# Two transformer blocks on one core: expert rows gathered one expert earlier, slot numbers made on chip, gate and up weights in one 2 MB transfer each

## The chip, the core and the metric

The kernel runs on one core of one Trainium2 chip. Its engines are TensorE (PE in the profile, with its weight loads as PEld), VectorE (DVE), ScalarE (ACT), GpSimd (POOL) and SyncE (SP), and 16 DMA engines move data between HBM and the on-chip memory. The metric is the device time of one execution in microseconds (us). The kernel before takes 3532.02 us, the median of three runs (3513.89, 3532.02, 3539.25).

## What is computed

The input is 512 tokens of 1024 numbers. The first block runs two layers (feed-forward, attention mix, feed-forward); the second block runs one layer of attention and then a mixture of 16 experts. The change touches only the experts and the routing ahead of them:

```python
def hierarchical_moe(h, rg_w, rg_b, re_w, re_b, w_gate, w_up, w_down):
    ...
    g_top_p, g_top_i = lax.top_k(g_probs, 1)              # one of 4 groups
    ...
    e_top_v, e_top_i = lax.top_k(e_logits, TOP_K)         # two of its 4 experts
    w_top = jax.nn.softmax(e_top_v, axis=-1) * g_top_p
    ...
    for e in range(N_EXPERTS):
        hid = jax.nn.silu(t @ w_gate[e]) * (t @ w_up[e])
        out = out + combine[:, e:e + 1] * (hid @ w_down[e])
```

The weights of an expert are gate and up of 1024 x 512 and down of 512 x 1024, all float32, so 2 MB each and 6 MB for an expert.

## The kernel before, in words

Each engine has one instruction stream, written out by hand, and semaphores tie the streams together. Everything up to the router (some 3067 us) is untouched by the change but for a few columns of the constant table.

**Routing.** DVE finds the two experts of each token (`route`, member of expert e or not in `member`). PE sums `member` over tokens with matmuls against "ones" and "strict" (task "rank", lines 1232 to 1239, 28 instructions in the trace), which gives each token its place among the tokens of its expert, its slot. DVE turns that into row numbers `row_id` (lines 2064 to 2074) and into the number of passes (one here). POOL then writes the token numbers with 8 indirect DMAs into the table `ids_scratch` in HBM (line 2182), waits for them, and reads the table back as `slot_ids` (line 2211).

**Experts, one step each.** Rows of the tokens of expert e are gathered from `h_scratch` by an indirect DMA that POOL issues (`gather_slots`, line 2191), into one of two buffers `slot_in` (part of the tile `lora`). PE transposes them (`turn_slots`, line 1247), ACT and DVE split the result into a high and a low part (`mine_hi`, line 1574; `mine_lo`, line 2095). Weights are split in the same way: ACT copies the high half (`xg_hi`, `xu_hi`, `xd_hi`, line 1569), and the low half is a subtraction, on DVE for gate and up (`xg_lo`, `xu_lo`, line 2088) and on POOL for down (`xd_lo`, line 2199). Each 2 MB matrix is handled as two halves j = 0 and 1 of 128x2048. The low half is written over the raw weights, so a half can be loaded again only when PE has used it (`x_used`).

The streams in step n are these. **PE**: gate(n) 24 matmuls, turn_hidden(n-1), up(n) 24 matmuls, turn_slots(n+1), down(n-1) 24 matmuls. **SP**: loads gate(n+1) half by half as PE frees the halves, then up(n+1) in the same way, then down(n). **ACT**: high halves of down(n-1), tanh(n), high part of the hidden rows, high halves of gate(n+1), mine_hi(n+1), high halves of up(n+1), and then the result of down out of the accumulators (`slots_out(n-1)`, line 1586). **DVE**: low part of the hidden rows, low halves of gate(n+1), mine_lo(n+1), the hidden rows of n, low halves of up(n+1). **POOL**, for expert e: wait until slot e is transposed, gather(e+2), low halves of down(e), wait for slots_out(e), scatter the result rows to `expert_scratch` (`store_slots`, line 2203).

After the last expert SP reads the result rows back, and DVE and ACT add them to the residual stream and normalize.

Of the kernel before, what the change touches and what calls it, by code (L numbers as in the profile page):

```python
# [45 lines left out]
for _name, _n in (("ident", 128), ("ones", 128), ("negones", 128), ("negtri", 128), ("causal", 128),  # L46
# [3 lines left out]
                  ("bucket_rows", 384), ("window_row", 384), ("row_base", 16), ("tok_ids", 16)):  # L50
# [4 lines left out]
def constant_table():  # L55
# [55 lines left out]
    put("row_base", np.tile(np.arange(16), (P, 1)))  # L111
    tok = r[:, None, None] + P * np.arange(TB)[None, None, :] + np.zeros((1, 2, 1))
    put("tok_ids", np.stack([tok, tok + S * np.arange(2)[None, :, None]], axis=3).reshape(P, -1))
# [81 lines left out]
def build(nc, a, out):  # L195
    with ExitStack() as ctx:
# [57 lines left out]
        row_id = ctx.enter_context(nc.sbuf_tensor("row_id", [P, 2, TB], mybir.dt.int32))  # L254
# [4 lines left out]
        id_blank = ctx.enter_context(nc.sbuf_tensor("id_blank", [P, 2 * NX * S // P], mybir.dt.int32))  # L259
        tok_ids = ctx.enter_context(nc.sbuf_tensor("tok_ids", [P, 2, TB, 2], mybir.dt.int32))  # L260
# [42 lines left out]
        slot_in = [lora[:, 2 * q:2 * q + 2, :].rearrange("p a b -> p (a b)") for q in range(2)]  # L303
        xhid = probs[:, 0, :]
# [58 lines left out]
        ids_dram = nc.dram_tensor("ids_scratch", [S * NX, 2], mybir.dt.int32, kind="Internal").ap()  # L363
# [68 lines left out]
        row_ready = sem("row_ready")  # L432
# [4 lines left out]
        blank_ready = sem("blank_ready")  # L437
        tok_ids_ready = sem("tok_ids_ready")
        ids_filled = sem("ids_filled")
        ids_stored = sem("ids_stored")  # L440
        ids_loaded = sem("ids_loaded")
# [109 lines left out]
        def _(sp):  # L551
# [156 lines left out]
            def x_weights(t, e, n):  # L708

                for j in range(2):  # L710
# [5 lines left out]
            def x_pass(n0):  # L716
# [7 lines left out]
                x_weights("d", NX - 1, n0 + NX - 1)  # L724
# [7 lines left out]
            with sp.If(n_p > 1):  # L732
                with sp.Fori(1, n_p) as ps_:
                    n0 = sp.snap(ps_ * NX)
                    x_weights("g", 0, n0)
                    x_weights("u", 0, n0)
                    x_weights("d", 0, n0)
                    x_pass(n0)
# [83 lines left out]
        def _(pe):  # L822
# [350 lines left out]
            for n, (name, i, ld) in enumerate(SEC_T):  # L1173
# [58 lines left out]
                elif name == "rank":  # L1232

                    for b in range(TB):
                        for j in range(b + 1):
                            mm(ps[:, b * 16:(b + 1) * 16], cst("strict" if j == b else "ones"), member[:, j, :],
                               start=j == 0, stop=j == b)
                    for b in range(TB):
                        m = mm(ps[:, 64:80], cst("ones"), member[:, b, :], start=b == 0, stop=b == TB - 1)
# [36 lines left out]
            def down_x(n):  # L1276
# [971 lines left out]
```

## Time and profile before

| | |
|---|---|
| median of three runs | 3532.02 us |
| profiled execution, its own time | 3498.08 us |
| its span | 3496.4 us |
| PE busy in the span | 3220.3 us (92%) |
| DVE, ACT, POOL busy | 1978.7, 1120.9, 223.1 us |
| from routing's `member` to the first gate matmul | 3066.95 to 3102.18 us |
| the 16 expert steps, to the last scatter | 3102.18 to 3463.52 us |

The profile is of one execution. Busy time of PE is an average over stages with different limits; the change is confined to the last 430 us, so the views of that stretch matter: what each engine waits for there, and the chain of work that ended last. Times of one instruction are given in us from the start of the span.

### The profile page before, as it was taken

What the parts mean: (1) busy time and instruction counts of PE and PEld (TensorE: products, weight loads), DVE (VectorE), ACT (ScalarE), POOL (GpSimd) and SP (SyncE); (2) the same over time, 40 slices, a digit from 0 to 9 for tenths busy, and PEclk for the clock granted to TensorE, in tenths of its full rate; (3) what the DMA queues carried; (4) which work ended last, traced back from release to release, by engine and by line L of the source; (5) the groups of instructions that cost most, each with busy time, mean ns of one, the idle gap of its engine ahead of it and who ended that gap; (6) DMA issues with size and microseconds to landing.
All of it is one profiled execution on the core that took longest, in us unless ns stands there. A gap on an engine that the chain in (4) does not pass through costs nothing.

```text
span 3496.4 us, 36407 instructions
## 1 busy us (share of the span) xinstructions
PE 3220.3 (92%) x12966; PEld 2312.3 (66%) x12966; DVE 1978.7 (57%) x2598; ACT 1120.9 (32%) x1655; POOL 223.1 (6%) x80
## 2 busy tenths in 40 slices
PE   6999899998999999999899998899979999958885
PEld 4888686555488877888685554688856454346764
DVE  5777623643377777777415451677760634247774
ACT  3122321435221223122322444321220642146664
POOL 0000000000000000000000000000000000036563
PEclk9999989858999999999998679999989967979997
DMA  5232132000232313222222000222214310248884
GB/s 150 87 105 96 46 79 48 25 1 1 72 108 84 108 61 109 93 99 92 49 64 52 1 1 25 96 96 88 92 57 77 98 37 25 104 169 312 310 313 178
DMA packets 235520, 324.15 MB, mean 93 GB/s; under 512 B 56544, under 2 KB 204024, under 8 KB 222984
## 3 DMA queue, kind: packets, MB, share of 16 engines
q1 hardware_dynamic: 229896, 312.07, 27.7%
q0 software_dynamic: 4928, 8.49, 0.7%
q10 hardware_dynamic: 576, 2.10, 0.1%
q8 instruction: 63, 1.03, 0.1%
q14 instruction: 57, 0.47, 0.0%
HBM read 316.78 MB, written 14.23 MB: 95 GB/s over the span
## 4 chain that ended last, share of the span: by engine, by line
PE 80%; DMA 6%; DVE 4%; issue 3%; ACT 3%; DVEq 3%; POOL 1%; SPq 1%; ACTq 1%; POOLq 0%
PE acc L898 11%; PE score L855 9%; PE score L856 9%; PE score L857 9%; PE acc L906 7%; PE score L940 5%; PE acc L961 5%; PE acc L884 4%; PE acc L886 4%; PE acc L885 4%; DMA lora<-h_scratch,slot_ids 3%; PE turn L949 3%; PE acc L1254 2%; DMA rel_scratch<-recip_tile 1%; PE score L1254 1%
## 5 line engine op out<-in xcount | busy, mean ns | idle before, releaser
L1739 DVE SCALAR_TENSOR_TENSOR x_T<-acc,x_T 128x512 f32<-128x512 f32 x352 | 242.9, 691 | 204.6 <-PE acc L886 204.3
L855 PE MATMUL score<-h_hi,gate_hi 128*128 128x512 f32 x704 | 279.0, 396 | 34.7 <-DVE h_lo L1693 29.2
L1719 DVE RECIPROCAL recip_tile<-exp_tile 128x512 f32<-128x512 f32 x88 | 295.1, 3353 | 6.5
L856 PE MATMUL score<-h_lo,gate_hi 128*128 128x512 f32 x704 | 277.7, 394 | 0.0
L857 PE MATMUL score<-h_hi,gate_lo 128*128 128x512 f32 x704 | 277.4, 394 | 0.0
L856 PE MATMUL score<-h_lo,up_hi 128*128 128x512 f32 x704 | 273.9, 389 | 0.0
L855 PE MATMUL score<-h_hi,up_hi 128*128 128x512 f32 x704 | 273.9, 389 | 0.0
L857 PE MATMUL score<-h_hi,up_lo 128*128 128x512 f32 x704 | 273.9, 389 | 0.0
L884 PE MATMUL acc<-hid_hi,down_hi 128*128 128x512 f32 x640 | 250.9, 392 | 8.7 <-DVE x_T L1739 8.7
L886 PE MATMUL acc<-hid_hi,down_lo 128*128 128x512 f32 x640 | 250.9, 392 | 0.0
L885 PE MATMUL acc<-hid_lo,down_hi 128*128 128x512 f32 x640 | 250.6, 392 | 0.0
L2182 POOL DMA_INDIRECT ids_scratch<-tok_ids,row_id x8 | 12.4, 1550 | 3061.5 <-DVE row_id L2074 3059.4
L1339 ACT ACTIVATE up_hi<-weights 128x2048 fp32r<-128x2048 f32 x44 | 84.3, 1917 | 321.0 <-PE score L857 321.0
L940 PE MATMUL score<-arena 64*128 64x256 f32 (+7 forms) x352 | 185.3, 623 | 1.6 <-ACT vcmp L1448 0.9
L855 PEld LDWEIGHTS score<-h_hi,gate_hi 128*128 128x128 f32 x704 | 134.7, 191 | 69.2 <-DVE h_lo L1693 33.9
L1339 ACT ACTIVATE down_hi<-weights 128x2048 fp32r<-128x2048 f32 x40 | 76.7, 1917 | 321.2 <-PE acc L886 321.2
L898 PE MATMUL acc<-h_T,weights 128*128 128x512 f32 x400 | 174.8, 599 | 2.6 <-DMA weights<-in_w_in 2.6
L961 PE MATMUL acc<-probs_T,arena 128*64 128x128 f32 x832 | 171.5, 351 | 0.0
L1389 ACT ACTIVATE exp_tile<-score 128x512 f32<-128x512 f32 x88 | 47.9, 596 | 370.0 <-PE score L857 370.0
L1419 ACT ACTIVATE probs_T<-turn 128x128 f32<-128x128 f32 (+3 forms) x224 | 87.1, 389 | 241.2 <-PE turn L949 240.9
L2088 DVE TENSOR_TENSOR xg_lo<-arena,xg_hi 128x2048 fp32r<-128x2048 f32 x32 | 133.3, 4202 | 42.8 <-ACT xg_hi L1569 42.8
L1353 ACT ACTIVATE h_T<-x_T 128x512 f32<-128x512 f32 x72 | 45.4, 631 | 346.4 <-DVEq L1742 110.0
(329 smaller groups left out, 6442.7 us busy)
## 6 DMA issues: line engine op xcount, KB each, us to landing
weights<-in_ffn_w_gate SPq DMA_DIRECT2D x44, 1024.0 KB, 5.4
weights<-in_ffn_w_up SPq DMA_DIRECT2D x44, 1024.0 KB, 5.4
weights<-in_ffn_w_down SPq DMA_DIRECT2D x44, 1024.0 KB, 5.5
arena<-in_expert_w_gate SPq DMA_DIRECT2D x32, 1024.0 KB, 6.6
arena<-in_expert_w_up SPq DMA_DIRECT2D x32, 1024.0 KB, 7.2
weights<-in_expert_w_down SPq DMA_DIRECT2D x32, 1024.0 KB, 5.2
weights<-in_w_in SPq DMA_DIRECT2D x23, 1024.0 KB, 5.5
weights<-in_w_out SPq DMA_DIRECT2D x12, 1024.0 KB, 5.2
```

The source lines that it names most:

```text
L855: mm(ps, hi[:, kc, cols], h_hi[:, kc, :], start=kc == 0, stop=False, skip_group_check=True)
L856: mm(ps, hi[:, kc, cols], h_lo[:, kc, :], start=False, stop=False, skip_group_check=True)
L857: return mm(ps, lo[:, kc, cols], h_hi[:, kc, :], start=False, stop=kc == KC - 1, skip_group_check=True)
L884: mm(acc[c % 2][:, :], hi[:, j, cols], hid_hi[:, 2 * par + j, :], start=j == 0, stop=False)
L885: mm(acc[c % 2][:, :], hi[:, j, cols], hid_lo[:, 2 * par + j, :], start=False, stop=False)
L886: m = mm(acc[c % 2][:, :], lo[:, j, cols], hid_hi[:, 2 * par + j, :], start=False, stop=j == 1)
L898: m = mm(ps[0:m_cols, :], s3(s, n_k, width)[:, kc, col:col + m_cols], rhs[:, kc, :], start=kc == 0, stop=kc == n_k - 1)
L906: m = mm(ps, *((h, w) if tokens else (w, h)), start=first and j == 0, stop=last and j == 2)
L940: mm(score[n % 4][:, 0:u["w"]], u["q"], u["k"], start=True, stop=True).then_inc(s_full, 1)
L961: m = mm(acc[t % 2][u["out"], u["blk"]], v[0:w, :], probs_T[0:w, n % 2, j * P:(j + 1) * P], start=u["first"] and j == 0, stop=u["last"] an ...
L1719: V.reciprocal(rt[:, :], et[:, c, :])
L1739: V.scalar_tensor_tensor(x_T[:, c, :], acc[c % 2][:, :], 0.5, x_T[:, c, :], ALU.mult, ALU.add).then_inc(acc_free[c % 2], 1)
```

## The change

Four things change, all in and just ahead of the experts.

1. **Slot numbers.** The table in HBM and its 8 scatters, its fill and its read-back are gone. DVE makes the slot of each token (`rank`) and a one-hot row of it (`slot_onehots`, 8 instructions of 128x128); PE multiplies the one-hot rows with the token numbers (8 matmuls of 128x32), and DVE turns the sums into `slot_ids` (`slot_numbers`). The rank matmuls are 5 wide ones instead of 28 narrow ones.
2. **Gather order.** POOL gathers three experts ahead instead of two.
3. **Last down weights.** The down weights of expert 15 go into the gate buffers, which are free by then, and are split by ACT and DVE instead of ACT and POOL.
4. **One transfer.** Gate and up weights of an expert are loaded by one DMA of 2 MB each, when PE has used both halves of the previous one; ACT waits for the whole 2 MB before either half.

```diff
             def x_weights(t, e, n):
 
+                if t != "d":
+                    sp.wait_ge(x_used[t], n * 2 + 2)
+                    both = arena[:, 0 if t == "g" else 8192:8192 if t == "g" else 16384]
+                    sp.dma_start(both.rearrange("p (j w) -> p j w", j=2)[:, :, 0:XG],
+                                 x_src[t][e].rearrange("p (j c) f -> p j (c f)", j=2)).then_inc(x_loaded_w[t][0], 16)
+                    return
                 for j in range(2):
...
-                x_weights("d", NX - 1, n0 + NX - 1)
+                for j in range(2):
+                    sp.wait_ge(x_used["g"], n0 * 2 + (NX * 2 + j + 1))
+                    sp.dma_start(x_raw["g"][j].rearrange("p (c f) -> p c f", c=2),
+                                 x_src["d"][NX - 1][:, 2 * j:2 * j + 2, :]).then_inc(xe_loaded[j], 16)
...
+                pe.wait_ge(onehot_ready, ps_ + 1)
+                for j in range(2 * TB):
+                    m = mm(score[3][:, 0:2 * NX], onehot[:, j, :], id_vals[:, j, :], start=j == 0, stop=j == 2 * TB - 1)
+                m.then_inc(ids_summed, 1)
...
                 for j in range(2):
-                    act.wait_ge(x_loaded_w[t][j], n * 16 + 16)
+                    act.wait_ge(x_loaded_w[t][j if t == "d" else 0], n * 16 + 16)
                     fn(x_hi[t][j][:, :], x_raw[t][j], ACT.Copy).then_inc(x_hi_ready[t], 1)
...
+                else:
+                    for j in range(2):
+                        act.wait_ge(xe_loaded[j], last * 16 + 16)
+                        fn(x_hi["g"][j][:, :], x_raw["g"][j], ACT.Copy).then_inc(xe_hi_ready, 1)
...
-            split_x("g", 0)
+            slot_onehots(0)
+            split_x("g", 0, (0,))
+            slot_numbers(0)
+            split_x("g", 0, (1,))
             split_x("u", 0)
...
-            pool.wait_ge(row_ready, 1)
-            for k in range(2):
-                for b in range(TB):
-                    pool.indirect_dma_start(
-                        out=ids_dram, out_offset=bass.IndirectOffsetOnAxis(ap=row_id[:, k, b:b + 1], axis=0),
-                        in_=tok_ids[:, k, b, :], in_offset=None).then_inc(ids_stored, 16)
...
-                pool.wait_ge(yslot_ready, n0 + 1)
-                pool.dma_start(slot_ids.rearrange("p e t -> p (e t)"),
-                               ids_dram.rearrange("(r e) t -> r (e t)", e=NX)[bass.ds(pool.snap(ps_ * P), P), :]
-                               ).then_inc(ids_loaded, 16)
-                pool.wait_ge(ids_loaded, ps_ * 16 + 16)
+                pool.wait_ge(ids_ready, ps_ + 1)
                 pool.sem_inc(ids_held, 1)
                 gather_slots(0)
                 gather_slots(1)
+                pool.wait_ge(slot_turned, n0 + 1)
+                pool.sem_inc(ids_held, 1)
+                gather_slots(2)
                 for e in range(NX):
-                    if e + 2 < NX:
-                        pool.wait_ge(slot_turned, n0 + (e + 1))
+                    if e + 3 < NX:
+                        pool.wait_ge(slot_turned, n0 + (e + 2))
                         pool.sem_inc(ids_held, 1)
-                        gather_slots(e + 2)
-                    split_down(n0 + e)
+                        gather_slots(e + 3)
+                    if e + 1 < NX:
+                        split_down(n0 + e)
```

On DVE, from the end of the rank task to the first expert, these rows stand before:

```order
L2064 SCALAR_TENSOR_TENSOR row_of<-acc,const 128x64
L2066 TENSOR_REDUCE passes<-acc 128x1
L2069 TENSOR_TENSOR rx<-row_of,rx 128x64 x2
L2072 TENSOR_REDUCE rx<-rx 128x4 x2
L2074 CAST row_id<-rx 128x4x2
L2076 TENSOR_SCALAR passes<-passes 128x1
L2079 SCALAR_TENSOR_TENSOR passes<-passes 128x1 x2
L2082 CAST n_passes<-passes 128x1
L2088 TENSOR_TENSOR xg_lo_65<-arena,xg_hi_71 128x2048
```

and these in the changed kernel at the same place:

```order
L2104 TENSOR_REDUCE rank<-rx 128x4 x2
L2107 TENSOR_SCALAR passes<-passes 128x1
L2110 SCALAR_TENSOR_TENSOR passes<-passes 128x1 x2
L2113 CAST n_passes<-passes 128x1
L2118 TENSOR_SCALAR lora<-const,rank 128x128 x8
L2137 TENSOR_TENSOR xg_lo_65<-arena,xg_hi_71 128x2048
L2126 TENSOR_SCALAR ids_f<-score 128x32
L2128 SCALAR_TENSOR_TENSOR ids_f<-score,ids_f 128x32
L2130 CAST slot_ids<-ids_f 128x32
L2131 TENSOR_SCALAR rank<-rank 128x8
L2137 TENSOR_TENSOR xg_lo_66<-arena,xg_hi_72 128x2048
```

The one-hot rows and the slot numbers have come in around the first low half of gate(0); the row numbers for the table are gone.

On SP, in the loop over the experts, the loads of one turn before:

```order
L713 ISA [waits xg_used]
L713 DMA arena<-in_expert_w_gate 128x2048
L711 REGISTER_ALU
L713 ISA [waits xg_used]
L713 DMA arena<-in_expert_w_gate 128x2048
L713 DMA arena<-in_expert_w_up 128x2048 [waits xu_used] x2
L711 ISA
L713 ISA [waits xd_used]
L713 DMA weights<-in_expert_w_down 128x2048
```

and in the changed kernel:

```order
L714 ISA [waits xg_used]
L714 DMA arena<-in_expert_w_gate 128x2x2048
L714 DMA arena<-in_expert_w_up 128x2x2048 [waits xu_used]
L718 ISA
L720 ISA [waits xd_used]
L720 DMA weights<-in_expert_w_down 128x2048
```

Two waits and two loads for gate have become one of each, behind the second half's use, and so for up; down is as it was.

On POOL, the first expert before (`lora` is where gathered rows land, `expert_scratch` takes the results):

```order
L2211 DMA slot_ids<-ids_scratch 128x32
L2214 REGISTER_ALU
L2191 DMA lora<-h_scratch,slot_ids 128x1024 x3
L2198 ISA
L2199 ISA
L2199 TENSOR_TENSOR xd_lo_69<-weights,xd_hi_75 128x2048
L2198 REGISTER_ALU
L2199 TENSOR_TENSOR xd_lo_70<-weights,xd_hi_76 128x2048
L2224 REGISTER_ALU
L2203 DMA expert_scratch<-probs_T,slot_ids 1024x1024
```

and in the changed kernel:

```order
L2236 DMA lora<-h_scratch,slot_ids 128x1024 x2
L2259 ISA
L2236 DMA lora<-h_scratch,slot_ids 128x1024
L2264 REGISTER_ALU
L2236 DMA lora<-h_scratch,slot_ids 128x1024
L2243 ISA
L2244 ISA
L2244 TENSOR_TENSOR xd_lo_69<-weights,xd_hi_75 128x2048
L2243 REGISTER_ALU
L2244 TENSOR_TENSOR xd_lo_70<-weights,xd_hi_76 128x2048
L2248 DMA expert_scratch<-probs_T,slot_ids 1024x1024
```

One gather more stands ahead of the first split of down weights; from then on a turn has one gather, two low halves and one scatter in the same order as before, the gather being for one expert later.

## Rows read from the trace of the kernel before

**Rows 1.** The page's first line, the span.

```profile
span 3496.4 us, 36407 instructions
```

**Rows 2.** Stretch: us; PE, PEld, DVE, ACT, POOL busy (count); clock, DMA share, GB/s.

```profile
3121.80:3427.80 306.00, 268.27 (x1177) 216.74 (x1178) 231.79 (x129) 202.79 (x167) 182.60 (x54) 0.95 0.84 305
```

**Rows 3.** Waits, 3080 to 3497 us: us in total, times, longest us.

```profile
PE turn L1247 <- DMA lora<-h_scratch,slot_ids: 61.4, 14, 26.1
```

**Rows 4.** Chain that ended last, routing and first two steps: start us, us, what.

```profile
3066.95 3.42 PE acc L1236 x20
...
3074.43 2.95 POOL ids_scratch L2182
...
3093.79 4.28 DMA lora<-h_scratch,slot_ids
...
3102.18 7.36 PE score L1254 x24
...
3121.84 7.76 PE score L1254 x24
```

**Rows 5.** Timeline after the rank task: start us, us, engine, instruction, count, [idle before].

```profile
3072.10 0.22 DVE L2064 SCALAR_TENSOR_TENSOR row_of<-acc,const 128x64 f32<-128x64 f32 x1 [5.14 <-PE acc L1239]
...
3074.19 4.48 DVE L2088 TENSOR_TENSOR xg_lo<-arena,xg_hi 128x2048 fp32r<-128x2048 f32 x2
...
3077.69 1.82 POOL L2182 DMA_INDIRECT ids_scratch<-tok_ids,row_id  x1 [0.31 <-issue]
```

**Rows 6.** Timeline of one expert step from its first gate matmul.

```profile
3206.40 3.13 SPq L713 DMA_DIRECT2D weights<-in_expert_w_down  x2
...
3209.19 0.49 PE L1254 MATMUL score<-xg_hi,mine_hi 128*128 128x512 f32 x1 [0.15 <-DVE mine_lo L2095]
...
3212.36 3.06 SPq L713 DMA_DIRECT2D arena<-in_expert_w_gate  x2
...
3214.58 1.92 ACT L1569 ACTIVATE xd_hi<-weights 128x2048 fp32r<-128x2048 f32 x1 [0.93 <-DMA weights<-in_expert_w_down]
...
3215.80 9.12 POOL L2199 TENSOR_TENSOR xd_lo<-weights,xd_hi 128x2048 fp32r<-128x2048 f32 x2
...
3218.18 3.05 SPq L713 DMA_DIRECT2D arena<-in_expert_w_up  x2
...
3219.78 9.50 DVE L2088 TENSOR_TENSOR xg_lo<-arena,xg_hi 128x2048 fp32r<-128x2048 f32 x2 [1.59 <-ACT xg_hi L1569]
...
3222.71 1.91 ACT L1569 ACTIVATE xg_hi<-arena 128x2048 fp32r<-128x2048 f32 x1 [2.96 <-DMA arena<-in_expert_w_gate]
3223.16 1.16 PE L1247 MATMUL turn<-const,lora 128*128 128x128 f32 x8 [2.29 <-DMA lora<-h_scratch,slot_ids]
```

**Rows 7.** The same step's end and the next one's start, by engine.

```profile
3229.20 1.27 DVE L2095 TENSOR_TENSOR mine_lo<-turn,mine_hi 128x512 fp32r<-128x512 f32 x2
...
3227.82 1.92 ACT L1569 ACTIVATE xu_hi<-arena 128x2048 fp32r<-128x2048 f32 x1 [0.42 <-DMA arena<-in_expert_w_up]
3230.05 1.09 ACT L1586 ACTIVATE probs_T<-acc 128x512 f32<-128x512 f32 x2 [0.31 <-PE acc L1254]
...
3232.01 3.01 POOL L2203 DMA_INDIRECT expert_scratch<-probs_T,slot_ids  x1 [7.09 <-ACT probs_T L1586]
3235.33 1.89 POOL L2191 DMA_INDIRECT lora<-h_scratch,slot_ids  x1 [0.30 <-issue]
3237.25 9.13 POOL L2199 TENSOR_TENSOR xd_lo<-weights,xd_hi 128x2048 fp32r<-128x2048 f32 x2
```

**Rows 8.** Chain that ended last, the last steps: start us, us, what.

```profile
3421.28 6.49 PE acc L1254 x24
...
3432.80 9.22 POOL xd_lo L2199 x2
...
3454.04 7.51 PE acc L1254 x24
...
3463.52 3.18 DMA expert_scratch<-exp_tile,slot_ids
```

More of the change, by code:

```diff
@@ L1232, in _ @@
                 elif name == "rank":
-                    for b in range(TB):
[L1235 to L1239, printed above, removed]
+                    every = member[:, :, :].rearrange("p b e -> p (b e)")
+                    mm(ps[:, 64:128], cst("ones"), every, start=True, stop=True)
+                    for j in range(TB - 1):
+                        mm(ps[:, 16 * (j + 1):64].rearrange("p (b e) -> p b e", e=16), cst("ones"),
+                           member[:, j:j + 1, :].broadcast_to([P, TB - 1 - j, 16]), start=j == 0, stop=False,
+                           skip_group_check=True)
+                    m = mm(ps[:, 0:64], cst("strict"), every, start=False, stop=True, skip_group_check=True)
                 m.then_inc(acc_full, 1)
@@ L1587, in slots_out, with step @@
                 m.then_inc(yslot_ready, 1)
-            def step(n, q, first=False, last=False, fresh=False):
+            def step(n, q, first=False, last=None, fresh=False):
                 if not first:
@@ L1597, in step @@
                     hidden_out(n - 1)
-                if not last:
+                if last is None:
                     split_x("g", n + 1)
@@ L1601, in step @@
                     split_x("u", n + 1)
+                else:
+                    for j in range(2):
+                        act.wait_ge(xe_loaded[j], last * 16 + 16)
+                        fn(x_hi["g"][j][:, :], x_raw["g"][j], ACT.Copy).then_inc(xe_hi_ready, 1)
                 if not first:
@@ L2103, in hidden_split, with step @@
                                 ALU.subtract).then_inc(xhid_split, 1)
-            def step(n, q, first=False, last=False):
+            def step(n, q, first=False, last=None):
                 if not first:
                     hidden_split(n - 1)
-                if not last:
+                if last is None:
                     split_x("g", n + 1)
@@ L2115, in step @@
                 V.scalar_tensor_tensor(xhid, xhid, 0.5, score[2 + q][:, :], ALU.mult, ALU.mult).then_inc(xhid_ready, 1)
-                if not last:
+                if last is None:
                     split_x("u", n + 1)
-            split_x("g", 0)
+                else:
+                    for j in range(2):
+                        dve.wait_ge(xe_hi_ready, last * 2 + j + 1)
+                        V.tensor_tensor(x_lo["g"][j][:, :], x_raw["g"][j], x_hi["g"][j][:, :], ALU.subtract
+                                        ).then_inc(xe_lo_ready, 1)
+            slot_onehots(0)
+            split_x("g", 0, (0,))
+            slot_numbers(0)
+            split_x("g", 0, (1,))
             split_x("u", 0)
```

110 lines of the change are left out of this document (65 added, 45 removed).

## The prediction, made before the changed kernel had run

> **What bounds the kernel now.** The change lies behind the router, so I read the page for the span [rows 1], then the stretches of the expert stage, then who waits for whom there, and last the timeline of one step, engine by engine. From the second gate matmul group (3121.84 us, [rows 4]) to the end of down(13) (3421.28 + 6.49 = 3427.77, [rows 8]) there are 14 steps of (3427.77 - 3121.84) / 14 = 21.85 us. PE is busy for 268 of these 306 us at a granted clock of 0.95, and the DMA engines for 0.84 of them [rows 2]: nothing is full, so waits set the step.
>
> The list of waits names one: PE's transposes wait 61.4 us for gathered rows, 26.1 of them once, ahead of the first expert, and so 35.3 us in 13 other waits, 2.7 us each [rows 3]. In the step that I follow (gate starts at 3209.19, call it s) it is 2.29 us [rows 6]. This is what the new gather order takes away.
>
> But a second chain ends at the same time, and the list hides it. DVE's two low halves of gate took 9.50 us (3219.78 to 3229.28, [rows 6]), where the same pair took 4.48 us ahead of the first expert [rows 5]. POOL's two low halves of down ran from 3215.80 to 3224.92 [rows 6], 5.14 us of that beside DVE, and DVE lost 5.02 us: while POOL subtracts, DVE stands still. mine_lo follows at 3229.20 [rows 7] and ends at 3230.47; down(n-1) was over just before 3230.05, when ACT took its result [rows 7]. So the next gate can start at 3230.5 with or without the gather's wait, and the gate at s itself had waited 0.15 us for mine_lo [rows 6]. Where the gather's wait goes, this chain (load of gate, ACT, DVE behind POOL, gate) remains, and the merged transfer lies in it.
>
> **Part 1, slot numbers.** From `member` to the first gate matmul it took 3102.18 - 3066.95 = 35.2 us [rows 4]: rank matmuls to 3072.10, a DVE block of 2.1 us to 3074.19 [rows 5], then 8 scatters, the table's way through HBM, and the gather only at 3093.79. Now: 5 rank matmuls instead of 28 that took 5.1 us, 0.18 each; between 0.18 and 0.4 each, as they are up to four times as wide, I take 1.1 us in all; to 3068.1. The DVE block has as many small instructions: 2.1, to 3070.2. Eight one-hot instructions of 128x128 have no row; the 128x64 of 0.22 us [rows 5] is the nearest, the 128x512 of 1.27 / 2 = 0.64 [rows 7] the far bound; I take 0.2 each, 1.6, to 3071.8. Eight matmuls of 32 columns, again 0.2 each, to 3073.5; DVE's first low half (2.24 us) covers them. Three small DVE instructions with drains 0.9, to 3075.0. POOL then issues the gather, which took 4.28 us to land from 3093.79 [rows 4]; beside a streaming DVE a POOL issue takes 1.82 us [rows 5] against about 1 without, so 5.3: 3080.5. Meanwhile DVE has three low halves to do (6.7) and the routing weights (1.0), to 3082.8, plus its load of the pass count, 1; mine_lo, 1.27 [rows 7], and the first gate at about 3085. That is 17 us less, 13 to 18 with the bounds.
>
> **Part 2, gather order.** POOL's turn keeps its order, so the split of down weights stays where it is; the gather issued at 3235.33 [rows 7] now serves a transpose one step later. It is covered by a whole step, 21.85 us, and landed in 9.3 us here. The 2.7 us of wait per step go, as far as nothing else ends there.
>
> **Part 4, one transfer.** Before, SP issued the first half of gate at 3212.36, 3.2 us into the step's gate, and the second as its row ends, at 3215.1 = s + 5.9; up likewise at 3218.18 and 3220.9 = s + 11.7 [rows 6]. Now each 2 MB goes out at the later time. How long 2 MB take is not in the trace as one DMA. The nearest is the pair of down loads: the first issued at 3206.40, the second 2.8 us later and before the first had landed; ACT took the second half at 3214.58 [rows 6], 8.2 us after the first issue for 2 MB. Bounds: the second down half alone took 5.4 us (3209.2 to 3214.58), and the gate pair, which runs beside a gather, 10.35 us (3212.36 to 3222.71) [rows 6]. I take 8.2 us, since the engines that move it were never idle in that pair. Two rings follow.
>
> Gate ring: gate starts at s; issue s + 5.9; load 8.2; one high half 1.92 [rows 6]; two low halves 4.48 if POOL is done; mine_lo 1.27; 0.1. That is 21.9 us to the next gate.
>
> Up ring: issue s + 11.7; load 8.2; on ACT two high halves of up 3.84, and only then, behind them, the result of down, 1.09 [rows 7], so it ends at s + 24.8 where before it ended at 3231.14 = s + 21.95. POOL's scatter waits for it (0.87 later, 3232.01), scatter and gather take 5.24 until the split starts, the split 9.13 [rows 7]; DVE, which stands still until then, starts mine_lo 4.28 us after the split's end (3224.92 to 3229.20), 1.27, 0.1, and gate starts at s + 45.7. This spans two steps: 22.9 us each. It is the longer one.
>
> So I take 22.9 us a step against 21.85: 14 x 1.05 = +14.7 us. The first step, gate(0) to gate(1), took 3121.84 - 3102.18 = 19.7 us [rows 4]. Its POOL is idle, so only the ring counts: gate 7.36 [rows 4], 0.3, 8.2, 1.92, 4.48, 1.27, 0.1: 23.6, so +3.9.
>
> On merged loads the Trainium skill ("DMA: Bandwidth & Descriptors", Rules for kernel authors) says to coalesce many small transfers into one large one, and gives a fixed part of about 2.0 us beside bytes at 436 GB/s (Anatomy of one DMA); by that, an estimate, 2 MB take 6.8 us, the up ring 22.2 us, and the whole sum comes out some 11 us lower. The same table says to issue a DMA early and to wait for it late, which speaks against this merge. The pair of down loads shows that the fixed part of a second transfer was hidden already.
>
> **Part 3, the end.** Before, down(13) ended at 3427.77, POOL split down(14) from 3432.80 for 9.22 us, then down(15), and PE started down(15) at 3454.04 (7.51), the last scatter at 3463.52 [rows 8]: 35.75 us. Now the up ring puts POOL's split of down(14) 0.8 us later, to 15.0 us after gate(15) starts; its second half of down 3.1, but low halves of down(15) follow on DVE at 15.0 for 4.48 and the hidden part 0.7, while ACT and the load are done by then (load issued at 5.9, 8.2 long, two high halves to 18, beside it); down(15) from 20.2, between 5.7 and 7.51 long, 2.0 to the scatter: 28 to 29.7 us. That is 7 us less.
>
> **Sum.** -17 + 3.9 + 14.7 - 7 = -5.4 us on the profiled execution's 3498.08 us. That execution lies 34 us below the median of the runs, 3532.02, which themselves spread over 25 us; I put the difference on the median: 3526 us.
>
> **Rivals.**
> *The load lands early.* At the low bound, 5.4 us, the up ring is 21.45 us: 14 x -0.4 = -5.6, first step +1.1, with head and end -28.5: 3503 us. For it: one issue and one completion in place of two. Against it: the pair's 8.2. At the high bound, 10.35, the gate ring is 24.05 us a step, and the sum +13: 3545.
> *The gather was all.* If the 13 waits go and nothing takes their place, -35.3 and -17 + 3.9 - 7: -55 us, 3477 us. For it: it is the only long wait that PE has [rows 3]. Against it: mine_lo ended at 3230.47, no earlier than PE needed it, and its chain gets longer. It needs a POOL split that no longer lies beside DVE's gate halves.
> *Slower.* PE's idle time moves from ahead of the transposes to ahead of gate, some 3 us of it. After the idle time ahead of gate(1) those 24 matmuls took 7.76 us [rows 4] instead of the 5.6 of a step with the clock at 2.4 GHz throughout. If every gate starts at 1.2 GHz, the gate ring is 2.2 longer, 24.1 us, 14 x 2.25 = +31.5 and the sum +11: 3543 us. It turns the sum positive from 23.3 us a step on, about one gate in two. For it: PE waits longer in one piece; against it: over 14 steps with waits of 2.7 us each the granted clock was 0.95 [rows 2].
> *The slot numbers don't come earlier* (DVE held by something else): +17 on the forecast, 3543.
>
> **Chances and numbers.** Forecast 0.53 (its own range 3503 to 3545), early load 0.17, gather was all 0.16, slower 0.10, slot numbers no earlier 0.04. A measurement of this kernel tells about 1% (35 us) from no change. Faster by that, below 3497: the third case and a little of the second, 0.19. Slower, above 3567: beyond every case worked out, 0.04. Within: 0.77. For 8 in 10 I go from 3482 (part of the gather case is left out) to 3552 (the slower cases and the spread of the runs).
>
> **What the new profile would show.** Right: first gate matmul near 3085; no wait of the transposes on gathers after the first; instead PE waits for mine_lo ahead of gate, about 3 us a step; ACT's result of down behind both high halves of up; POOL's split ending as DVE's gate halves start; 22 to 23 us a step. Wrong: 2 MB landing in under 6.5 us, DVE's halves at 4.5 us with steps under 21, or gate matmuls at half clock in most steps.

## The result, and the profile after

The changed kernel takes 3544.23 us (median of 20 runs), the kernel before 3516.24 us beside it; by these medians it is 28 us slower. The ratio here and in the table below compares only the runs within 1.5% of the fastest one of their kernel (for e1 and for the second timing of e11 these are three runs): 1.0113, with a 95% interval of 1.0068 to 1.0157, so slower by about 40 us (24 to 55). I had forecast 5.4 us less and given 4 in 100 to a loss of over 1%; the time lies in my range (3482 to 3552 us), on the side that I thought unlikely.

The profiled execution took 3549.24 us. Its page begins (compare [rows 1]):

```profile
span 3547.4 us, 36320 instructions
```

It is 51 us longer than the profile of before, but 28.5 of these lie ahead of the change: `member` starts at 3095.17 us here and at 3066.66 before, with the same work up to there. The same row before:

```profile
3066.66 0.23 DVE L1961 TENSOR_TENSOR member<-rx 128x64 f32<-128x64 f32 x1
```

So I measure from `member` to the last result scatter: 3515.24 - 3095.17 = 420.1 us, against 3463.52 - 3066.66 = 396.9. That is 23.2 us more in the stretch that the change touches.

**Head.** The timeline behind `member` (start us, us, engine, instruction, count, [idle before <- what ended it]):

```profile
3095.17 0.23 DVE L1988 TENSOR_TENSOR member<-rx 128x64 f32<-128x64 f32 x1
...
3098.67 1.65 DVE L2118 TENSOR_SCALAR lora<-const,rank 128x128 f32<-128x128 f32 x8
...
3100.38 3.62 PE L1330 MATMUL score<-id_vals,lora 128*128 128x32 f32 x16 [3.60 <-DVE lora L2118]
...
3104.57 0.18 DVE L2130 CAST slot_ids<-ids_f 128x32 int32<-128x32 f32 x1
...
3105.72 2.32 POOL L2236 DMA_INDIRECT lora<-h_scratch,slot_ids  x1 [3105.27 <-DVE slot_ids L2130]
...
3111.34 1.97 PE L1259 MATMUL turn<-const,lora 128*128 128x128 f32 x8 [7.34 <-DMA lora<-h_scratch,slot_ids]
...
3115.40 0.79 PE L1266 MATMUL score<-xg_hi,mine_hi 128*128 128x512 f32 x1 [2.09 <-DVE mine_lo L2144]
```

From `member` to the first gate matmul it is 20.2 us now; before it was 3102.18 - 3066.66 = 35.5 [rows 4] (the prediction's 3066.95 is the start of the rank matmuls, 0.3 us behind `member`): 15.3 us won. The eight matmuls of the token numbers take 3.62 us in 16 rows, not the 1.6 that I put.

**Steps.** From gate(1) at 3140.33 to gate(15) at 3486.00 there are 14 steps of 24.69 us; from gate(1) to gate(15) before, 3121.84 to 3427.59, it was 21.84. The stretch of these 14 steps (us; PE, PEld, DVE, ACT, POOL busy (count); granted clock, DMA share, GB/s), to hold against [rows 2]:

```profile
3140.30:3486.00 345.70, 282.89 (x1176) 226.47 (x1177) 169.18 (x127) 197.12 (x167) 170.73 (x53) 0.91 0.72 272
```

DVE is busy for 169 us instead of 232: its halves no longer stand still behind POOL. But the DMA engines fell from 0.84 to 0.72 and the clock from 0.95 to 0.91. The list of waits from the head to the end (us in total, times, longest) has turned round against [rows 3]:

```profile
ACT xg_hi L1593 <- DMA arena<-in_expert_w_gate: 121.9, 15, 9.6
...
PE score L1266 <- DVE mine_lo L2144: 74.2, 16, 10.2
```

PE no longer waits for gathers (once, 7.34 us, ahead of the first expert), but in each step from gate(2) on some 4.4 us ahead of gate. The chain of work that ended last is the same in every step; one of them (start us, us, what):

```profile
3413.02 8.12 PE score L1266 x24
3421.14 0.02 issue
3421.15 0.04 SPq L714
...
3421.29 8.60 DMA arena<-in_expert_w_gate
3429.89 0.02 issue
3429.91 1.92 ACT xg_hi L1593
3431.84 0.02 issue
3431.86 0.05 DVE xg_lo L2137
3431.91 2.16 issue
3434.07 2.28 DVE xg_lo L2137
3436.36 0.60 DVEq L2162
3436.96 0.61 DVE mine_lo L2144
3437.57 0.14 issue
3437.70 7.39 PE score L1266 x24
```

Gate run, load, high half, two low halves, mine_lo, gate: the gate ring of the prediction, not its up ring. Over the profile the 16 gate runs take 7.1 to 8.6 us, 7.7 in the mean, and the 15 loads 8.4 to 10.5, 9.04 in the mean; 7.7 + 0.15 + 9.04 + 1.93 + 4.5 + 1.2 + 0.15 = 24.7 us.

Gate takes that long since the clock is at 1.2 GHz for part of it. Stretches of 1 us of one gate (us, PE busy (count), granted clock, DMA share, GB/s); PE had waited 4.2 us:

```profile
3240.00:3241.00 1.00, 1.00 (x5) 0.78 0.87 369
3241.00:3242.00 1.00, 1.00 (x3) 0.50 0.22 90
3242.00:3243.00 1.00, 1.00 (x4) 0.50 0.06 25
3243.00:3244.00 1.00, 1.00 (x4) 0.52 0.00 0
3244.00:3245.00 1.00, 1.00 (x6) 1.00 0.02 8
```

For 3 us of the run PE has 1.2 GHz (0.50), then 2.4 again. In nine of the 16 runs the clock falls as here, 0.3 to 1.2 us behind the run's start, and the run takes 7.3 to 7.4 us; in the other seven it is at 0.50 from the start on, for 3 to 6 us, and the run takes 7.1 to 8.6. The last two columns show the other loss: the DMA engines stand still for the rest of gate, as nothing may be loaded before its last matmul.

**End.** From gate(15) to the last scatter 29.2 us, before 3463.52 - 3427.59 = 35.9 [rows 8]. So: -15.3 (head) + 5.3 (first step, 24.93 for 19.66) + 14 x 2.85 = 39.9 (steps) - 6.7 (end) = +23.2 us.

### The profile page after: what moved, and what is told of

Its sections match the earlier page's. It is cut to its first block, busy times and chain, and to the rows that moved or that the text cites. A ratio compares the mean times of both kernels' runs of the same rounds, so it can differ in the third digit from the quotient of the medians.

```text
span 3547.4 us, 36320 instructions
## 1 busy us (share of the span) xinstructions
PE 3269.2 (92%) x12964; PEld 2341.1 (66%) x12964; DVE 1927.8 (54%) x2613; ACT 1115.7 (31%) x1655; POOL 190.7 (5%) x66
## 4 chain that ended last, share of the span: by engine, by line
PE 80%; DMA 6%; DVE 5%; ACT 3%; DVEq 3%; issue 2%; SPq 1%; ACTq 1%; POOLq 0%
PE acc L909 11%; PE score L866 9%; PE score L867 9%; PE score L868 9%; PE acc L917 7%; PE acc L972 5%; PE score L951 5%; PE acc L895 4%; PE acc L897 4%; PE acc L896 4%; DMA arena<-in_expert_w_gate 4%; PE score L1266 4%; PE turn L960 3%; DVE xg_lo L2137 1%; DMA rel_scratch<-recip_tile 1%
## 5 line engine op out<-in xcount | busy, mean ns | idle before, releaser
L951 PE MATMUL score<-arena 64*128 64x256 f32 (+7 forms) x352 | 195.0, 653 | 1.6 <-ACT vcmp L1472 0.9
L2236 POOL DMA_INDIRECT lora<-h_scratch,slot_ids x16 | 23.5, 1467 | 3129.1 <-DVE slot_ids L2130 3105.3
L972 PE MATMUL acc<-probs_T,arena 128*64 128x128 f32 x832 | 181.7, 368 | 0.0
L2137 DVE TENSOR_TENSOR xg_lo<-arena,xg_hi 128x2048 fp32r<-128x2048 f32 x32 | 72.0, 2288 | 150.2 <-ACT xg_hi L1593 150.2
```

What stands on the lines that cost most here:

```text
L951: mm(score[n % 4][:, 0:u["w"]], u["q"], u["k"], start=True, stop=True).then_inc(s_full, 1)
L972: m = mm(acc[t % 2][u["out"], u["blk"]], v[0:w, :], probs_T[0:w, n % 2, j * P:(j + 1) * P], start=u["first"] and j == 0, stop=u["last"] an ...
```

## Experiments

Theory: in the changed kernel the gate ring sets the step, because the merged transfer may be issued only after the whole gate run, and because PE, idle ahead of gate, then runs it partly at 1.2 GHz. Rivals: the up ring of the prediction; the size of one transfer; another part of the change. The step below is the time from gate(1) to gate(15) divided by 14, "stretch" the time from `member` to the last scatter, both from each run's profile; the ratio is to the kernel before, timed beside it.

| kernel | step, us | stretch, us | ratio (95%) |
|---|---|---|---|
| before, two profiles | 21.84, 21.75 | 396.9, 393.9 | 1.0040 (1.0008 to 1.0073) against itself |
| changed, two profiles | 24.69, 24.65 | 420.1, 419.3 | 1.0113 (1.0068 to 1.0157), 1.0100 (1.0061 to 1.0140) |
| e1 gate and up in two | 20.81 | 358.8 | 0.9816 (0.9741 to 0.9890) |
| e2 before, merged | 24.64 | 441.6 | 1.0119 (1.0064 to 1.0175) |
| e3 gate in two | 22.57 | 389.4 | 1.0028 (0.9991 to 1.0065) |
| e4 up in two | 24.72 | 419.7 | 1.0094 (1.0055 to 1.0133) |
| e5 two, both late | 23.87 | 409.8 | 1.0086 (1.0048 to 1.0124) |
| e6 PE kept busy | 23.15 | 399.4 | 1.0059 (1.0020 to 1.0097) |
| e7 own rows first | 21.50 | 375.0 | 0.9965 (0.9933 to 0.9997) |
| e8 before, gather order | 20.96 | 382.8 | 0.9994 (0.9966 to 1.0022) |
| e9 before, down split on DVE | 20.92 | 383.3 | 0.9975 (0.9946 to 1.0003) |
| e10 e1, down split on DVE | 19.29 | 338.1 | 0.9879 (0.9822 to 0.9937) |
| e11 e10, own rows between | 18.68, 18.73 | 327.4, 328.6 | 0.9836 (0.9776 to 0.9895), 0.9763 (0.9686 to 0.9840) |
| e13 changed, e7 and down on DVE | 20.37 | 355.8 | 0.9929 (0.9883 to 0.9975) |

### The merged transfer undone, or alone (e1, e2)

```diff
             def x_weights(t, e, n):
-                if t != "d":
-                    sp.wait_ge(x_used[t], n * 2 + 2)
-                    ...
-                    return
                 for j in range(2):
...
-                    act.wait_ge(x_loaded_w[t][j if t == "d" else 0], n * 16 + 16)
+                    act.wait_ge(x_loaded_w[t][j], n * 16 + 16)
```

e2 is the same edit the other way round, in the kernel before.

> The changed kernel with gate and up weights loaded in two transfers of 1 MB again, each as soon as PE has used its half; slot numbers, gather order and last down weights stay changed. Theory (the merged transfer is the loss: in the changed kernel PE waits in all 16 steps for the chain load of gate, high half, low halves, mine_lo, and the load is issued only when the whole gate run is over): that chain gets out of the way. What binds then is DVE standing still while POOL subtracts: DVE has 0.69 + 4.49 + 1.28 + 1.37 + 4.49 = 12.3 us a step and POOL's split 9.16, together 21.5 us, so 21.5 to 22 us a step, against 24.69 in the changed kernel and 21.85 before. With the head's -15 and the end's -6.5 us the whole is 3516 - 21 = 3490 to 3500 us, ratio about 0.994 to the kernel before. Rival 1 (the 2 MB transfer is not the loss, the new gather order or the new slot numbers are): steps stay near 24.7 us, 3540 us, ratio 1.007 to 1.015. Rival 2 (the waits on gathers were the only bound before): steps near 19.5 us, 3516 - 21 - 33 = 3462 us, ratio 0.985.

> The kernel before with the merged gate and up transfers alone. Theory: the same chain binds, near 24.7 us a step, as in the changed kernel; without the gains of head (15 us) and end (6.5 us) the whole is 3516 + 14 x 2.84 + 5.3 = 3561 us, ratio 1.013, up to 1.017 if the last steps' POOL split is late too. PE's waits on gathered rows go, though the gather order is the old one, since the rows have landed by the time up is over. Rival 1 (another part makes the steps long): steps stay at 21.9 us, 3516 us, ratio 1.00. Rival 2 (the gather waits add to the new ones): 24.7 + 2.7 = 27.4 us a step, 3516 + 14 x 5.5 + 5 = 3598 us, ratio 1.023.

e1: steps of 20.81 us, 35 to 38 us less in the stretch than before, ratio 0.9816 (by the medians of all runs, 3486.5 and 3509.34 us, 0.9935). Without the merge the other three parts are a gain, and the new gather order and slot numbers are not the loss. The step is below my 21.5 us, so DVE's work and POOL's don't all exclude each other. Two steps of e1 in the timeline:

```profile
3225.57 9.18 POOL L2238 TENSOR_TENSOR xd_lo<-weights,xd_hi 128x2048 fp32r<-128x2048 f32 x2
...
3229.44 9.67 DVE L2131 TENSOR_TENSOR xg_lo<-arena,xg_hi 128x2048 fp32r<-128x2048 f32 x2 [2.09 <-ACT xg_hi L1587]
...
3240.46 0.49 PE L1260 MATMUL score<-xg_hi,mine_hi 128*128 128x512 f32 x1 [2.59 <-DVE mine_lo L2138]
...
3241.67 4.49 DVE L2131 TENSOR_TENSOR xu_lo<-arena,xu_hi 128x2048 fp32r<-128x2048 f32 x2
...
3244.86 10.34 POOL L2238 TENSOR_TENSOR xd_lo<-weights,xd_hi 128x2048 fp32r<-128x2048 f32 x2
...
3247.34 0.69 DVE L2145 TENSOR_TENSOR xhid_lo<-turn,xhid_hi 128x512 fp32r<-128x512 f32 x1 [1.18 <-ACT xhid_hi L1597]
```

In the first, DVE's pair of gate halves loses 5.2 us of the 5.3 that lie beside POOL, and PE waits 2.59 us for mine_lo behind it. In the second it is POOL that lost a us (10.34 for 9.18), as DVE was inside a low half when POOL began; and the hidden part, which reads one operand from the accumulators (`turn`), took its usual 0.69 us in the midst of POOL's run, as it did in all 15 steps of e1 where it lay there. Of the DVE instructions seen beside POOL's subtraction only the low halves, with both operands from the buffers and none from the accumulators, are held up. Together these take 4 x 2.24 + 9.16 = 18.1 us a step; that doesn't fill 20.81, but the halves that are held up lie in the chain ahead of gate.

e2: 24.64 us a step in the kernel before too, 44.8 us more in the stretch, as the theory had it (45), ratio 1.0119. The merge alone makes the loss.

### Which of the two transfers (e3, e4)

```diff
-                if t != "d":
+                if t == "u":
                     sp.wait_ge(x_used[t], n * 2 + 2)
```

In e4 it is "g" in place of "u"; ACT's waits go with it.

> The changed kernel with gate in two transfers again, up still in one. Theory (it is gate's transfer that binds, through gate, load, high half, low halves, mine_lo): nearly the whole loss comes back, 21.5 to 23 us a step (the up ring of the prediction, 22.9, is the upper end), 3495 to 3515 us, ratio 0.994 to 1.0. Rival (the up transfer binds, as the prediction had it, or both do): steps stay above 24 us, ratio 1.007 or more.

> The changed kernel with up in two transfers again, gate still in one. Theory (gate's chain alone binds): steps stay at 24.3 to 24.7 us, the time stays that of the changed kernel, ratio 1.008 to 1.013 to the kernel before. Rival (the up ring binds): steps fall to 22 us or less, ratio below 1.0.

With gate in two the step falls to 22.57 us, with up in two it stays at 24.72. So gate's transfer binds, and up's does not as long as gate is merged. But e3's 22.57 is nearly the 22.9 us that the prediction worked out for the up ring, and 1.8 us above e1: with the gate ring out of the way the up ring is there. In the timeline of e3, from up's load in the step whose gate starts at 3205.13:

```profile
3216.87 0.55 SPq L714 DMA_DIRECT2D arena<-in_expert_w_up  x1
...
3229.07 1.06 ACT L1610 ACTIVATE probs_T<-acc 128x512 f32<-128x512 f32 x2
...
3234.53 9.19 POOL L2244 TENSOR_TENSOR xd_lo<-weights,xd_hi 128x2048 fp32r<-128x2048 f32 x2
...
3239.66 8.42 DVE L2137 TENSOR_TENSOR xg_lo<-arena,xg_hi 128x2048 fp32r<-128x2048 f32 x2 [2.64 <-ACT xg_hi L1593]
```

The result of down ends at s + 25.0 (predicted 24.8); DVE's halves end at 3248.08, and gate, two steps on, starts at 3249.42 = s + 44.3 (predicted 45.7). e3 is no faster than the kernel before (1.0028, where I had expected 0.994 to 1.0).

### Late or large (e5)

```diff
                 if t != "d":
                     sp.wait_ge(x_used[t], n * 2 + 2)
-                    both = ...
-                    sp.dma_start(both...)
-                    return
                 for j in range(2):
-                    sp.wait_ge(x_used[t], n * 2 + j + 1)
+                    if t == "d":
+                        sp.wait_ge(x_used[t], n * 2 + j + 1)
```

> The changed kernel with gate and up in two transfers of 1 MB each, but both issued only when PE has used both halves, and ACT waits for both: the number of transfers is that of the kernel before, the time of their issue is that of the changed kernel. Theory (it is the late issue that costs, not the size of one transfer): 24.3 to 25.0 us a step, ratio 1.008 to 1.013 as in the changed kernel. Rival (one 2 MB transfer is itself slow, two side by side are quicker): the load falls from 8.7 to under 7 us, steps under 23.2 us, ratio 1.004 or less.

The chain of e5 has loads of 6.9 to 9.3 us, 7.96 in the mean, counted from the issue of the second half; the first goes out 0.5 us earlier, so the 2 MB land 8.5 us after the first issue, against 9.04 in one piece. The step is 23.87 us: of the 3.9 us that the merge adds to e1's step at most 0.8 belong to the form of the transfer, and a part of these is luck with the clock, since 3 of its 15 gate runs took 5.75 us. My band for the step (24.3 to 25.0) was missed, the rival's (under 23.2) too; the ratio, 1.0086, is that of the theory. It is the lateness.

### PE kept busy ahead of gate (e6)

```diff
                 if not first:
                     down_x(n - 1)
+                if not last:
+                    for k in range(14):
+                        mm(score[1 - q][:, :], mine_hi[q][:, k % 4, :],
+                           mine_hi[q][:, 0:4, :].rearrange("p c t -> p (c t)"), start=True, stop=True)
```

> The changed kernel with 14 matmuls of 128x512 of no use put on PE behind each down, into the accumulator that the next gate starts anew: they fill some 3.2 us of the 3.8 to 4.7 us for which PE waits ahead of gate. Theory (gate takes 7.3 to 8.6 us in place of 5.6 because TensorE is granted 1.2 GHz after that wait): gate falls to 5.6 to 6 us, steps from 24.7 to 22.9 us, 15 x 1.8 = 27 us less than the changed kernel, 3517 us, ratio about 1.003. Rival 1 (the lower clock has another cause, the weights' arrival or the state of the run): gate stays at 7.4 us, steps at 24.7 us, ratio 1.011. Rival 2 (more work on PE costs clock elsewhere): gate falls but up and down get longer, ratio 1.007 or more.

One step of it in the timeline, and then in the chain that ended last:

```profile
3220.47 3.36 PE L1321 MATMUL score<-mine_hi 128*128 128x512 f32 x14
3224.65 0.49 PE L1266 MATMUL score<-xg_hi,mine_hi 128*128 128x512 f32 x1 [0.81 <-DVE mine_lo L2148]
```

```profile
3224.65 5.76 PE score L1266 x24
...
3230.57 9.57 DMA arena<-in_expert_w_gate
```

Behind filled waits gate takes 5.72 to 5.76 us from gate(2) on, and the steps are 23.15 us. So the slow gate runs do come from PE's wait, and they make 1.5 us of the step. The stretch is 21 us shorter than in the changed kernel (theory: 27); the loads became a little longer, 9.21 us in the mean of 15. The ratio, 1.0059, lies between the two kernels; its interval alone would not tell it from the changed kernel's. The Trainium skill ("TensorE: Matmul & The Clock Gate", Part 1) says that the clock is set by how busy the array has lately been; the rows agree, with 7.1 to 8.6 us behind waits of 3.8 to 6.0 us (10.2 ahead of gate(1)) and 5.75 where the wait was filled.

### The own rows out of the gate ring (e7)

```diff
-                    split_x("g", n + 1)
                     mine_out(n + 1, 1 - q)
+                    split_x("g", n + 1)
                     split_x("u", n + 1)
```

These lines are ACT's; on DVE `mine_split` moves ahead of `split_x("g")` in the same way.

> The changed kernel with the slot's own rows split ahead of the gate weights, on ACT and on DVE (mine_hi before xg_hi, mine_lo before xg_lo); the merged transfers stay. Theory (PE waits for the chain load, high half, two low halves, mine_lo): the second low half (2.24 us) and mine_lo (1.2 us) leave it, and half 0 of gate may start: 24.7 - 3.4 = 21.3 us a step, down to 20.5 if the shorter wait also gives some clock back; the up ring of the prediction allows 21.2. 15 x 3.4 to 4.2 = 51 to 63 us less than the changed kernel: 3481 to 3493 us, ratio 0.991 to 0.995 to the kernel before. Rival (something else than mine_lo's place holds gate): steps above 24 us, ratio 1.008 or more.

21.50 us a step, 45 us less in the stretch than the changed kernel, merged transfers and all: to have a low half and mine_lo out of the gate ring is worth 3.2 us a step. Part of that is the clock: from gate(2) on PE doesn't wait ahead of gate, and the gate runs take 5.62 to 5.64 us. What then ends last is the prediction's up ring, piece by piece:

```profile
3233.80 10.40 DMA arena<-in_expert_w_up
...
3246.04 1.90 ACT xu_hi L1593
3247.94 0.97 ACT exp_tile L1610 x2
...
3250.16 0.51 POOL expert_scratch L2248
...
3252.19 1.01 POOL lora L2236
3253.20 0.03 issue
3253.23 9.11 POOL xd_lo L2244 x2
```

The ratio (0.9965) is a little worse than I expected (0.991 to 0.995).

### What bound the kernel before (e8, e9)

e8 is the new gather order alone. e9 takes the low halves of down from POOL and puts them on DVE, ahead of the hidden part; POOL's `split_down` is gone:

```diff
                 if not first:
+                    split_x("d", n - 1)
                     hidden_split(n - 1)
```

> The kernel before with the new gather order alone (three experts ahead), two transfers, old slot numbers, POOL splitting all down weights. Theory (the gather's waits go, but DVE standing still behind POOL keeps the step): 20.8 us a step as with all changes but the merged transfer, against 21.84 before, 14 x 1.04 = 15 us less, about 3490 us, ratio 0.996. Rival 1 (the gathers were the only bound): 19.2 us a step, 14 x 2.65 = 37 us less, ratio 0.9895. Rival 2 (POOL's chain keeps the step whole, the wait only moves): 21.8 us, ratio 1.000.

> The kernel before with the low halves of the down weights on DVE in place of POOL, nothing else. Theory (two chains held the step of the kernel before at the same length): with POOL's subtraction gone DVE never stands still, but the chain gather (9.3 us to land) - transposes (1.2) - down (5.7) - its result (1.4) - scatter and gather issue (some 4 to 6) stays at 21.0 to 21.8 us a step, and PE waits for gathered rows longer than before, 3 us or more each; at the end some 7 us go, since the last two down splits take 4.5 us each instead of 9.2: 7 to 18 us less in all, ratio 0.995 to 0.998. Rival (DVE standing still was the only bound): steps of 19.5 us, 14 x 2.3 + 7 = 39 us less, ratio 0.989.

Each takes away one of the two chains named in the prediction, and each gains little: 20.96 and 20.92 us a step, 11 to 14 us in the stretch, ratios 0.9994 (expected 0.996) and 0.9975. "The gather was all" (0.9895) is out. In e9 the chain that is left runs through the gather:

```profile
3212.54 9.18 DMA lora<-h_scratch,slot_ids
3221.77 1.16 PE turn L1247 x8
3222.92 5.61 PE acc L1254 x24
...
3228.86 1.07 ACT probs_T L1586 x2
...
3230.82 0.43 POOL expert_scratch L2205
3231.25 1.09 issue
3232.34 9.42 DMA lora<-h_scratch,slot_ids
```

I had expected longer waits there, 3 us or more; they were 2.2 (26.6 us in 12). Both together, with the head and the end, are e10.

### A version that beats both (e10, e11, e13)

e10 is e1 with the down split on DVE. e11 puts the own rows between the two gate halves, on ACT and on DVE. e13 keeps the merged transfers, with e7's order and the down split on DVE.

```diff
-                    split_x("g", n + 1)
+                    split_x("g", n + 1, (0,))
                     mine_split(n + 1, 1 - q)
+                    split_x("g", n + 1, (1,))
```

> The changed kernel with gate and up in two transfers again and, in addition, the low halves of the down weights on DVE in place of POOL. Theory (with two transfers DVE standing still behind POOL is what bounds the step: 20.8 us, PE waiting up to 2.6 us for mine_lo): DVE then has 12.5 + 4.5 = 17 us of work a step and never stands still, its halves take 2.24 us each throughout, and PE bounds the step with some 19.1 us of work: 19.3 to 19.8 us, 15 x 1.2 = 18 us less than the same kernel with POOL (3486 us, ratio 0.982), about 3468 us, ratio 0.976. Rival 1 (POOL's subtraction doesn't hold DVE up, the loads do): steps stay near 20.8 us, ratio 0.982. Rival 2 (DVE becomes the bound since its order makes the gate halves late): steps above 21 us, ratio 0.985 or more.

> Two transfers, down split on DVE (as in the run before that had both), and now the slot's own rows between the two gate halves: on ACT high half 0, mine_hi, high half 1; on DVE low half 0, mine_lo, low half 1. Theory (there the chain second half of gate - 7.7 us to land - high half 1.93 - low half 2.29 - mine_lo 1.2 - gate still bounds the step at 19.3 us): gate can start on half 0 without the second one, so PE alone bounds the step: 18.2 to 18.7 us, 14 x 0.8 = 11 us less, ratio to the kernel before 0.981 to 0.985. Rival (the DMA engines, busy 0.87 of that stretch, are the bound): steps stay at 19.1 to 19.4 us and PE waits for gate's second half inside the run, ratio 0.986 to 0.988.

> The changed kernel, merged transfers kept, with the own rows ahead of the gate weights and the down split on DVE. Theory (with the own rows first the merged transfers still bound the step, now through POOL: up load, its high halves, the result of down, scatter, POOL's split, down, 21.5 us): with POOL out of that chain the gate chain is left, gate 5.6 + load 8.7 to 9.5 + high half 1.93 + low half 2.24 + 0.3 = 18.8 to 19.6 us, and PE's own 18.5: 19.0 to 20.0 us a step, ratio 0.983 to 0.988, so that merging costs at most 1 us a step against two transfers when nothing else hangs on it. Rival (the idle time of the DMA engines ahead of each gate load can't be made up): steps of 20.5 us or more, ratio 0.991 or more.

e10: 19.29 us a step, as expected; in time 0.9879, not the expected 0.976, and its interval overlaps that of e1 (0.9816), so the ratios don't set the two apart; the medians of all runs, 0.9853 against 0.9935, and the stretch, 338.1 against 358.8 us, do.

e11: 18.68 us a step. In its second profile, a stretch of 14 steps (columns as for the changed kernel):

```profile
3101.00:3364.00 263.00, 254.43 (x1178) 208.21 (x1179) 235.10 (x157) 201.68 (x168) 47.47 (x25) 1.00 0.96 357
```

PE is busy 254 of 263 us at a clock of 1.00 and the DMA engines 0.96: PE and the loads are both nearly full, so little seems left in the order of the work. Measured twice, it came out at 0.9836 and 0.9763 of the kernel before (the second time I had expected 0.979 to 0.987), some 58 and 83 us less, and it is further still below the changed kernel.

e13: 20.37 us a step, between theory (19.0 to 20.0) and rival (20.5 or more); the ratio, 0.9929, is the rival's. That is 1.7 us a step above e11, which differs in the transfers and also in the place of the own rows. Its chain runs mostly through up, whose 2 MB took 10.2 to 10.7 us there, and then through up's first half straight to PE, or through both high halves, down's result and down's high half on ACT.

### The amount (second profiles)

> The kernel before, unchanged, in a second profile. Routing's end to the last result scatter took 396.9 us in the first profile of it (steps of 21.84 us, one of them 25.05) and 420.1 us in the changed kernel, a difference of 23.2 us, where the two kernels' times differ by some 40 us (24 to 55). If the first profile of the kernel before had by chance long steps: 380 to 388 us here, steps of 20.9 to 21.4 us. If it was typical: 394 to 400 us, and the rest of the difference lies ahead of the changed code, where both run the same instructions.

> The changed kernel, unchanged, in a second profile. Theory (its step is the chain gate run, load, high half, low halves, mine_lo): 24.3 to 24.9 us a step, 415 to 421 us from routing's end to the last result scatter, gate runs of 7.3 to 8.6 us, ratio 1.009 to 1.013. Rival (its first profile, at a clock of 0.896, had by chance a lower clock in the gate runs): gate runs of 5.6 us, steps of 22.9 us, 393 to 398 us.

> The best kernel so far (two transfers, down split on DVE, own rows between the gate halves) once more, beside the other two: 18.5 to 18.9 us a step, 325 to 331 us from routing's end to the last scatter, that is 66 to 72 us less than 396.9; ratio to the kernel before 0.979 to 0.984. If the first profile of the kernel before was a long one by 10 to 15 us: 0.983 to 0.987.

The stretch repeats within 3 us: 393.9 for before, 419.3 for the changed kernel, 328.6 for e11. So the change costs 23 to 25 us there, and the gate runs at 1.2 GHz belong to the kernel (7.3 to 8.7 us in the second profile). The times differ by 35 to 40 us by the ratios, and by 28 and 33 by the medians. The other 10 to 17 us were not located. The kernel before, timed against itself, came out 0.4% (14 us) longer, so a gap of that size is what this measurement leaves open. Against the mean stretch of before, 395.4 us, the ratio says 8 to 17 us more than the stretch in e3 to e8, e10 and e13 too, whatever they change, so this gap does not look like the work of the merge. It is not in all: in e9 it is 3 us, e11 has 10 more the first time and 16 less the second, e2 4 less, and e1 28 less. `member` started anywhere between 3043 and 3115 us in these profiles, with the same work ahead of it but for a few constants.

## Why the prediction was wrong

**Right.** Head: -17 forecast, -15.3 measured; the token-number matmuls took 2 us more than I put. End: 7 us less forecast, 6.7 measured, down(15) 21.4 us behind gate(15) where I had 20.2. That the gathers' waits would go and bring little by themselves, because a second chain ends at the same time: in e8 the step is 0.9 us shorter, of 2.7 us waited. That PE would wait for mine_lo ahead of gate instead. That the up ring is there: 22.57 us in e3 and, without DVE in it, the chain of e7. It was not what bound the changed kernel.

**Wrong: the size of the gate ring, and so the choice of the ring.** The prediction says "issue s + 5.9; load 8.2", "21.9 us to the next gate", and of the up ring "It is the longer one". Two terms were mis-sized:

- *Gate run.* I put 5.6 us and the issue at s + 5.9. It took 7.7 in the mean. That is the rival "If every gate starts at 1.2 GHz", which I gave 0.10 and priced at 24.1 us a step and 3543 us, and it stood among my signs of being wrong; e6 shows its cause and its size, 1.5 us a step. That 3543 is so near the measured 3544.23 is luck: it counts from 3532.02 us, where the kernel before took 3516.24 this time, and has the load at 8.2. By its own numbers the sum turned positive with two gates in three at 1.2 GHz (1.4 of 2.2 us), not one in two. I had let the mean clock of 0.95 over steps with waits of 2.7 us speak against it, though the row at hand, gate(1) with 7.76 us, came behind a wait of 6.0 us ahead of gate. A mean over a stretch doesn't say what one run gets behind its own wait.
- *Load.* I put 8.2 us, the pair of down loads, and took 10.35 as the far bound; the mean was 9.04 (8.4 to 10.5). By the prediction's own working the high bound gave 24.05 us a step. The Trainium skill's fit ("DMA: Bandwidth & Descriptors", Anatomy of one DMA) gives 6.8 us for 2 MB, an estimate; the page states it for DMAs that GpSimd issues, these are SyncE's, and in the two profiles of the changed kernel no load of gate took less than 8.1. The same page's rule to issue early and wait late (Rules for kernel authors) speaks against the merge, and e5 agrees: the late issue alone makes a step of 23.87 us.

Together 1.9 + 0.9 = 2.8 us on 21.9: 24.7 us, past the up ring's 22.9. Over 14 steps this is 25 us, and 1.3 more in the first step (24.93 for 23.6): with -5.4 that would be +21; head and end make up the 2 us that are left to +23.2.

**The chances.** The two terms were treated as separate cases, each with its own rival, and neither rival reached 1%. Both came true at once, and their 2.8 us a step lie past the up ring. Had I put both in, the sum would have been +21 us, 0.6%; a loss of over 1% (0.04) would still have been outside every case, and the part of the measured 1.1% beyond these 21 to 23 us has no cause shown.

## What to carry to other kernels

Merging two loads of a buffer that is freed in halves puts off the first half's load to the second's release; where the next use hangs on that load, the step grows with the delay, however well the bytes are packed (here by 3.1 us, e5 against e1). Before a wait is moved to a new place, price what runs right behind it on TensorE at 1.2 GHz. And in a ring of load, split and matmul, look first at what needn't be in it: here the order of two small instructions (e7) gave back 3.2 us a step with the merged transfers kept, where undoing the merge (e1) gave 3.9.

## What the runs showed of the hardware

- **A wait of PE is paid twice.** In the changed kernel 24 matmuls behind waits of 3.8 to 6.0 us took 7.1 to 8.6 us instead of 5.75. In nine of 16 runs the granted clock fell only 0.3 to 1.2 us into them, with PE busy again; in seven it was at 0.50 when they began. 14 matmuls of no use in the wait (3.36 us) removed it. Behind waits of 2.6 us it varied: in e3, of ten runs behind such a wait, four took 5.7 us and six 7.2 to 7.4.
- **DVE stands still while POOL subtracts.** A pair of low halves took 9.67 us in e1 beside POOL's 9.18, and 4.49 in the changed kernel, where POOL was idle by then. A DVE subtraction that reads the accumulators was not held up (0.69 us beside POOL). With POOL's 9.2 us done on DVE in 4.5 us the step fell from 20.81 to 19.29 us (e1, e10).
- **One 2 MB transfer was not quicker than two of 1 MB** (e5): 9.04 us from issue to landing against 8.5 from the first issue of the two.
